# Banded attention scores from 64-row fp32 products to stacked single-pass halves, with a trip through DRAM

**Trace summary.** One profiled execution on the slowest core, in us unless ns is written; L12 is line 12 of the kernel. 1 busy time (PEld: TensorE's weight loads), 2 busy tenths in 40 slices (PEclk: granted clock), 3 DMA queues, 4 the chain that ended last, 5 costly groups with the idle time before them and its releaser, 6 DMA issues.

```text
span 2587.0 us, 33189 instructions
## 1 busy us (share of the span) xinstructions
PE 2482.1 (96%) x13182; PEld 2079.7 (80%) x13182; DVE 991.7 (38%) x1474; ACT 723.0 (28%) x1147; POOL 689.0 (27%) x423
## 2 busy tenths in 40 slices
PE   7999998799989999999999999999999999999997
PEld 5777776699967788888888887888888788887886
DVE  4155633545443421311312235113333353557533
ACT  4134354222321200100101121135444113655022
POOL 2211111343322333433333332311111231111321
PEclk8999998799989999999999998999999999999998
DMA  5211111322331111111111112633441346424422
GB/s 188 96 33 50 33 51 65 74 56 56 119 136 43 34 50 47 49 49 49 49 49 49 49 49 91 219 94 94 115 114 42 133 156 162 116 80 147 146 90 90
DMA packets 247261, 220.54 MB, mean 85 GB/s; under 512 B 42513, under 2 KB 219447, under 8 KB 245608
## 3 DMA queue, kind: packets, MB, share of 16 engines
q1 hardware_dynamic: 225416, 164.36, 22.3%
q10 hardware_dynamic: 21728, 54.57, 5.9%
HBM read 161.12 MB, written 59.87 MB: 85 GB/s over the span
## 4 chain that ended last, share of the span: by engine, by line
PE 93%; DVE 2%; DMA 1%; ACT 1%; POOL 0%; issue 0%; POOLq 0%; ACTq 0%; DVEq 0%; SPq 0%; PEldq 0%; PEld 0%
PE PS L282 40%; PE PS L301 18%; PE PS L1770 4%; PE PS L2420 3%; PE PS L418 3%; PE PS L1725 3%; PE PS L1976 2%; PE PS L632 2%; PE PS L1268 2%; PE PS L1262 2%; PE PS L653 1%; PE PS L1965 1%; PE PS L2259 1%; PE PS L1279 1%; PE PS L641 1%; PE PS L410 1%
## 5 line engine op out<-in xcount | busy, mean ns | idle before, releaser
L253 POOL CAST Wh<-Wraw 128x1024 fp32r<-128x1024 f32 x145 | 151.7, 1046 | 1518.5 <-PE PS L282 643.1
L255 POOL TENSOR_TENSOR Wl<-Wraw,Wh 128x1024 fp32r<-128x1024 f32 x145 | 377.6, 2604 | 20.9
L1644 ACT ACTIVATE rbuf<-PS 128x1024 f32<-128x1024 f32 x32 | 32.9, 1028 | 495.3 <-PE PS L282 484.8
L282 PE MATMUL PS<-Fh,Wh 128*128 128x512 f32 x512 | 157.6, 389 | 0.0
L282 PE MATMUL PS<-Fl,Wh 128*128 128x512 f32 x512 | 157.6, 389 | 0.0
L282 PE MATMUL PS<-Fh,Wl 128*128 128x512 f32 x512 | 157.6, 389 | 0.0
L282 PE MATMUL PS<-XAh,Wh 128*128 128x512 f32 x440 | 140.2, 400 | 8.8 <-POOL Wl L255 6.0
L301 PE MATMUL PS<-XAh,Wh 128*128 128x512 f32 x328 | 136.0, 415 | 2.1 <-POOL Wl L255 2.1
L282 PE MATMUL PS<-XAl,Wh 128*128 128x512 f32 x440 | 136.6, 392 | 0.0
L282 PE MATMUL PS<-XAh,Wl 128*128 128x512 f32 x440 | 136.4, 391 | 0.0
L301 PE MATMUL PS<-XAl,Wh 128*128 128x512 f32 x328 | 135.7, 414 | 0.0
(11 more groups left out here) (429 smaller groups left out, 5419.2 us busy)
## 6 DMA issues: line engine op xcount, KB each, us to landing
Wraw<-in_w_in SPq DMA_DIRECT2D x67, 512.0 KB, 4.1
Wraw<-in_w_ffn_in SPq DMA_DIRECT2D x32, 512.0 KB, 4.0
Wraw<-in_w_ffn_out SPq DMA_DIRECT2D x32, 512.0 KB, 4.0
x_scr<-hT SPq DMA_DIRECT2D x2, 4096.0 KB, 14.2
Wraw<-in_w_out SPq DMA_DIRECT2D x16, 512.0 KB, 4.1
gate_scr<-gbuf ACTq DMA_DIRECT2D x16, 512.0 KB, 2.7
gin<-gate_scr ACTq DMA_DIRECT2D x8, 1024.0 KB, 7.1
xtok<-in_x SPq DMA_DIRECT2D x4, 1024.0 KB, 8.5
```

The lines of the kernel that those rows point to most:

```text
L253: pool.tensor_copy(Wh[:, slot], Wraw[:, slot])
L255: pool.tensor_tensor(Wl[:, slot], Wraw[:, slot], Wh[:, slot].bitcast(F32), ALU.subtract).then_inc(w_ready, 1)
L282: mm = pe.matmul(PS[:, 2 * slot + b, :], w[:, slot, k], x[:, b * 512:(b + 1) * 512], start=(c == 0 and m == 0), stop=(c == len(xs) - 1 and ...
```

**Old kernel.**

| what | number |
| --- | --- |
| measured time, median | 2589.55 us |
| span of the profiled execution | 2587.0 us |
| TensorE matmul, busy | 2482.1 us, 96% |
| VectorE / ScalarE / GpSimd, busy | 38% / 28% / 27% |
| TensorE, 40 to 120 us | 77.5 of 80 us busy, granted clock 1.00 |
| TensorE, 120 to 400 us | 280.0 of 280 us busy, granted clock 1.00 |
| VectorE / ScalarE, 200 to 300 us | 60.6 / 40.7 of 100 us busy |
| first and last score matmul start | 103.8 us, 405.6 us |
| score matmuls (L632), busy | 54.5 us in 128 records |
| copy of a projected tile into attT (L691) / a 1024-column VectorE operation on it (L392), mean | 1.03 us / 1.28 us |
| wait of the value transposes (L617) for that copy | 1.1 us |
| unit to unit (score product to score product) in the window shown below | 253.95 to 258.93 us |

**Task.**

```python
def _windowed_gqa(q, k, v, bias, in_window, sink):
    ...
    qb = q.reshape(B, nb, BLOCK, ATTN_KV_HEADS, ATTN_GROUP, ATTN_HEAD_DIM)
    kb, vb = _band(k), _band(v)
    scores = jnp.einsum("bnqkgd,bnskd->bnkgqs", qb, kb).astype(jnp.float32) * (ATTN_HEAD_DIM ** -0.5)
    scores = scores + bias.reshape(ATTN_KV_HEADS, ATTN_GROUP, BLOCK, 3 * BLOCK)[None, None]
    ...
    probs = jax.nn.softmax(jnp.concatenate([scores, sink_col], axis=-1), axis=-1)[..., :-1]
    out = jnp.einsum("bnkgqs,bnskd->bnqkgd", probs.astype(v.dtype), vb)
    return out.reshape(B, S, ATTN_Q)

def first_block(...):
    ...
    xn = _rmsnorm(h, norm_mix_w[l])
    proj = xn @ w_in[l]
    q_a, k_a, v_a, qkv_g, z_g, a_g, b_g = jnp.split(proj, SPLIT_POINTS, axis=-1)
    attn = _windowed_gqa(...)
    gdn = _gdn_mixer(...)
```

**Change tried.** Every query and key tile is split on its way out of PSUM into a high part (ScalarE) and a low part (VectorE), both are stored in DRAM, and the stacked forms are read back. `bq` holds for each head the high part of its 64 channels on rows 0 to 63 and the low part on rows 64 to 127, for one block of queries, in two buffers. `bk` holds the key high part on both row halves, and the key low part on both row halves. A score is two single-pass fp32r products of 128 rows, accumulated. The key tile is projected first, then the four query tiles, then the values. Loads of a block's queries are put between the weight loads on SyncE's queue. Several semaphores are merged to make room for the new ones (not shown).

```diff
-        attT = sb("attT", [P, 6, S], F32, R + 48)
+        bst_h, bst_l = sb("bst_h", [P, 2, S], F32R, R + 16), sb("bst_l", [P, 2, S], F32R, R + 24)
+        vT = sb("vT", [P, S], F32, R + 32)
+        bk = sb("bk", [P, 2, 2, S], F32R, R + 48)
+        bq = sb("bq", [P, 2, H8, P], F32R, R + 64)
+        bq_scr, bk_scr = dram("bq_scr", [2, 4, P, S]), dram("bk_scr", [2, P, S])
...
         def sp_phase1(sp):
...
             sp.wait_ge(line_sb, 1)
             sp.dma_start(line_one, line[:]).then_inc(line_out, 16)
-            load_group(sp, N_ATT + 4, 2, a["w_in"], 512, loop=False)
+            sp.wait_ge(bs_out[0], 32)
+            load_keys(sp)
+            sp.wait_ge(w_ready, 3)
+            load_q(sp, 4)
+            load_group(sp, N_ATT + 5, 1, a["w_in"], 640, loop=False)
...
             sp.dma_start(bias[:], ...).then_inc(bias_in, 16)
-            load_group(sp, N_CONV + 1, 1, a["w_in"], QKV0 + P, loop=False)
-            load_group(sp, N_CONV + 2, 14, a["w_in"], QKV0 + 2 * P)
-            load_tile(sp, N_AB, N_AB % 2, cols(a["w_in"], AB0, 16)).then_inc(w_in[N_AB % 2], 16)
+            sp.wait_ge(bs_out[0], 96)
+            sp.wait_ge(bs_out[1], 64)
+            load_queries(sp, 0)
+            todo = [((f - 2.5) * UW / len(BAND_FILL), "tile", f) for f in range(1, len(BAND_FILL))]
+            todo += [(H8 * (n - 1), "queries", n) for n in range(1, NT)]
+            for _, what, x in sorted(todo):
+                if what == "queries":
+                    if x >= 2:
+                        sp.wait_ge(w_s, H8 * (x - 1))
+                    load_queries(sp, x)
+                else:
+                    n = N_CONV + x
+                    load_tile(sp, n, n % 2, cols(a["w_in"], QKV0 + x * P, P if n < N_AB else 16)).then_inc(w_in[n % 2], 16)
+
+        def load_keys(sp):
+            for half in range(2):
+                sp.dma_start(bk[HD * half:HD * half + HD].bitcast(F32), bk_scr.rearrange("x (v p) t -> p x v t", p=HD)
+                             ).then_inc(table_in, 16)
+
+        def load_queries(sp, n):
+            for half in range(2):
+                for v in range(2):
+                    src = bq_scr[half, :, HD * v:HD * v + HD, n * P:(n + 1) * P].rearrange("j p c -> p j c")
+                    sp.dma_start(bq[HD * half:HD * half + HD, n % 2, 4 * v:4 * v + 4].bitcast(F32), src
+                                 ).then_inc(bq_in[n % 2], 16)
...
             def scores(u):
                 n, h = divmod(u, H8)
                 lo, hi, _, _ = band(n)
-                rows_ = slice(HD * (h // 4), HD * (h // 4) + HD)
+                if u == 0:
+                    pe.wait_ge(table_in, 64)
+                if h == 0:
+                    pe.wait_ge(bq_in[n % 2], 64 * (n // 2 + 1))
                 if u >= 2:
                     pe.wait_ge(w_red, u - 1)
-                pe.matmul(PS[:, 2 + u % 2, 0:(hi - lo) * P], attT[rows_, h % 4, n * P:(n + 1) * P],
-                          attT[rows_, 4, lo * P:hi * P], start=True, stop=True).then_inc(w_s, 1)
+                for x in range(2):
+                    mm = pe.matmul(PS[:, 2 + u % 2, 0:(hi - lo) * P], bq[:, n % 2, h], bk[:, x, h // 4, lo * P:hi * P],
+                                   start=(x == 0), stop=(x == 1))
+                mm.then_inc(w_s, 1)
...
         def act_phase1(act):
...
-            for j in range(6):
-                act.wait_ge(mm_done, j + 1)
-                act.activation(attT[:, j], pair(j % 2), ACT.Copy, scale=-0.125 if j < 4 else 1.0).then_inc(ps_free, 1)
-                if j == 1:
+            for n in range(5):
+                act.wait_ge(mm_done, n + 1)
+                if n >= 2:
+                    act.wait_ge(bs_out[n % 2], 32 * (n // 2))
+                act.activation(bst_h[:, n % 2], pair(n % 2), ACT.Copy, scale=-0.125 if n else 1.0).then_inc(bs_hi, 1)
+                act.wait_ge(bs_hi, n + 1)
+                act.wait_ge(bs_lo, n + 1)
+                for half, x in enumerate((bst_h, bst_l)):
+                    act.dma_start(bq_scr[half, n - 1] if n else bk_scr[half], x[:, n % 2].bitcast(F32)
+                                  ).then_inc(bs_out[n % 2], 16)
+                if n == 1:
                     act.wait_ge(line_ps, 1)
                     act.activation(line[:], PS[0:H8, 4, :], ACT.Copy).then_inc(line_sb, 1)
+            act.wait_ge(mm_done, 6)
+            act.activation(vT[:], pair(1), ACT.Copy).then_inc(ps_free, 1)
...
         def dve_phase1(dve):
...
+            for n in range(5):
+                dve.wait_ge(bs_hi, n + 1)
+                dve.scalar_tensor_tensor(bst_l[:, n % 2], pair(n % 2), -0.125 if n else 1.0, bst_h[:, n % 2].bitcast(F32),
+                                         ALU.mult, ALU.subtract).then_inc(bs_lo, 1)
+                dve.wait_ge(bs_lo, n + 1)
+                dve.sem_inc(ps_free, 1)
```

More of the change, by code:

```diff
@@ L244, in landed @@
         def landed(n):
-            return 16 * (n // 2 - 1)
+            return 16 * (n // 2 - 1 - (n % 2 == 0))
         def split_slot(pool, n, landed, slot):
@@ L423, in build @@
         const_in, vec_in, x_in = sem("const_in"), sem("vec_in"), [sem(f"x_in{i}") for i in range(4)]
-        par_in, eps_ok = sem("par_in"), mixer_sem("eps_ok")
+        par_in, filled = sem("par_in"), mixer_sem("filled")
         xT_done, xT_act, xT_dve = sem("xT_done"), sem("xT_act"), sem("xT_dve")
-        pv_psum, setup_done = sem("pv_psum"), sem("setup_done")
-        spill, x_back, store_in = sem("spill"), sem("x_back"), sem("store_in")
+        pv_psum = sem("pv_psum")
+        spill, x_back = sem("spill"), sem("x_back")
         x_scr = dram("x_scr", [P, KT, S])
@@ L433, in build, with load_q @@
         q_view = a["w_in"][:, 0:512].rearrange("(k p) (a j f) -> a j p k f", p=P, a=2, f=HD)
-        q_in = [sem(f"q_in{j}") for j in range(4)]
-        def load_q(sp, j):
+        q_in = [sem(f"q_in{slot}") for slot in range(2)]
+        def load_q(sp, n):
             for half in range(2):
-                sp.dma_start(Wraw[:, j % 2, :, half * HD:(half + 1) * HD], q_view[half, j]).then_inc(q_in[j], 16)
+                if n == 0:
+                    dst, src = Wraw[:, 0, 4 * half:4 * half + 4], cols(a["w_in"], 512)[:, 4 * half:4 * half + 4]
+                else:
+                    dst, src = Wraw[:, n % 2, :, half * HD:(half + 1) * HD], q_view[half, n - 1]
+                sp.dma_start(dst, src).then_inc(q_in[n % 2], 16)
         def sp_phase0(sp):
@@ L490, in act_phase0 @@
                 if half:
-                    act.wait_ge(eps_ok, 1)
+                    act.wait_ge(filled, 1)
                     act.activation(ss[:, 0:NT], ss[:, 0:NT], ACT.Sqrt, scale=1.0 / D, bias=eps[:, 0:1]).then_inc(root_done, 1)
@@ L500, in dve_phase0 @@
             dve.memset(eps[:, 0:1], EPS)
-            dve.memset(eps[:, 1:2], SUBLN_EPS).then_inc(eps_ok, 1)
+            dve.memset(eps[:, 1:2], SUBLN_EPS).then_inc(filled, 1)
             for g in BY_DVE:
@@ L515, in build @@
         Craw = sb("Craw", [P, 12, S], F32, R)
-        attT = sb("attT", [P, 6, S], F32, R + 48)
+        bst_h, bst_l = sb("bst_h", [P, 2, S], F32R, R + 16), sb("bst_l", [P, 2, S], F32R, R + 24)
[3 more added lines that the diff above has]
+        bq_scr, bk_scr = dram("bq_scr", [2, 4, P, S]), dram("bk_scr", [2, P, S])
+        bs_hi, bs_lo = mixer_sem("band_stacked_hi"), mixer_sem("band_stacked_lo")
+        bs_out = [mixer_sem(f"band_stacked_out{i}") for i in range(2)]
+        bq_in = [mixer_sem(f"band_queries_in{i}") for i in range(2)]
         cpad = [sb("cpad0", [P, S + 4], F32, R + 72), sb("cpad1", [P, S + 4], F32, 27)]
@@ L529, in build @@
         att_h, att_l = dram("att_h", [P, 4, S]), dram("att_l", [P, 4, S])
-        oh_in, relb_ok, line_ps, line_sb, line_out, bias_in = [mixer_sem(x) for x in (
-            "oh_in", "relb_ok", "line_ps", "line_sb", "line_out", "bias_in")]
+        table_in, line_ps, line_sb, line_out, bias_in = [mixer_sem(x) for x in (
+            "table_then_keys_in", "line_ps", "line_sb", "line_out", "bias_in")]
         att_out, w_hi = mixer_sem("att_out"), mixer_sem("band_hi")
@@ L555, in sp_phase1 @@
         def sp_phase1(sp):
-            sp.dma_start(onehot[:], a["consts"][0:33, C_OH:C_OH + 512]).then_inc(oh_in, 16)
-            sp.dma_start(relb[0:32, :], a["rel_bias"]).then_inc(oh_in, 16)
+            sp.dma_start(onehot[:], a["consts"][0:33, C_OH:C_OH + 512]).then_inc(table_in, 16)
+            sp.dma_start(relb[0:32, :], a["rel_bias"]).then_inc(table_in, 16)
             sp.dma_start(x_scr, hT[:]).then_inc(spill, 16)
-            for j in range(2, 4):
-                sp.wait_ge(w_ready, j - 1)
-                load_q(sp, j)
+            for n in range(2, 4):
+                sp.wait_ge(w_ready, n - 1)
+                load_q(sp, n)
             sp.wait_ge(line_sb, 1)
             sp.dma_start(line_one, line[:]).then_inc(line_out, 16)
-            load_group(sp, N_ATT + 4, 2, a["w_in"], 512, loop=False)
+            sp.wait_ge(bs_out[0], 32)
```

(37 more changed lines are left out.)

**Forecast.** TensorE was taken to bound the banded attention; 22.6 us saved in 48 units plus 4 us in 16 made 26.6 us, less 1 us charged for the DRAM trip, giving 2564 us, range 2558 to 2574.

**After the run.** The edit saved 1.4% of the run time.

The kernel takes 2554.87 us (median of 4 runs, 2551.39 to 2556.25) against 2589.16 us before in the same comparison: a ratio of 0.9864, 95% interval 0.985 to 0.9878. It is faster by 34.3 us, where 25 us had been forecast (2564 us, with 2558 as the lower end of the range).

What follows compares the result with a forecast made beforehand.

Steps and rivals of the forecast that it cites:

- the last query tile's trip through DRAM: Before the first scores: 9 to 12 us exposed, beside the 11 us value projection, eviction wait and transposes; charged 1 us.
- the rival of late loads in every block: Query and weight loads 4 us late in all eight blocks, clock lowered: over 30 us, about 2594 us; slower given 0.05.
- the price of the two fp32 passes: Middle-block score: 0.84 us on TensorE against about 0.37 us for two single-pass products, saving 0.47 us in 48 units.
- the 0.34 us step behind it: On TensorE after a middle block's score: taken as unchanged, 0.34 us in both kernels.

**Why the prediction came out too small.**

The change replaced each of 64 fp32 score products on 64 rows by two single-pass products on 128 rows, and fed them through DRAM. Measured: 2554.87 us against 2589.16 us, 34.3 us less. Predicted: 2564 us.

- **Main cause of the measured gain.** The stretch that holds the scores shrank from 301.8 to 263.1 us, 38.7 us. Two things make it, the row count a little more than half. With the scores on 128 rows but still in fp32 the stretch was 280.5 us: the row count alone gives 21.3 us. With the scores in single passes but still on 64 rows it was 284.5 us: the format alone gives 17.3 us. Their sum, 38.6 us, is within 0.1 us of what both together give. Counted from the kernel after, where only the score products differ, the parts are the same: 21.4 us for the row count and 17.4 us for the format.
- **How the row count costs time.** In the kernel before the load of a 64-row score's weights starts at 253.95 us together with the score, and the next load at 254.79 us together with the next product, after 0.55 us without a load. With 128 rows the loads start ahead of their matmuls, by 0.03 and 0.18 us. With 64-row scores in single passes they start together again. Much of the price lies outside the score: between the single-pass scores on 64 and on 128 rows the value products in front take 0.70 us from start to start and not 0.59, the score 0.55 and not 0.44, the fill product behind 0.34 and not 0.22. Over 64 units the row count costs 21.3 us, 0.33 us each. The price is measured. That the late weight loads are its cause is a reading of the traces, and no run has 64-row products in a long row of their own, so whether the change of row count costs the time or each 64-row product does is not shown; the neighbours' 0.11 and 0.12 us speak for the change.
- **What the Trainium skill says of it.** The Trainium skill states on its page TensorEngine Tiling (Array Packing), under Key Properties, that changing the tiling mode, as between full rows and 64-row tiles, drains TensorE. These traces are in keeping with that, at 0.33 us for the 64-row products of one score between 128-row ones; the drain itself stands in no view.
- **The right part.** TensorE bounds this stretch, and what a unit saves there reaches the end: the scores' stretch less the later start is 33.2 us of the 34.3. The fill work was always ready, the value projection covered the last query tile's trip through DRAM, and TensorE was never idle for a query load, so the rival of late loads in every block did not come about. The trip had little to spare: with the single-pass scores on 64 rows TensorE waited 0.3 us for a query load, once.
- **The step that failed.** The prediction took the 0.84 us between the start of a score and the start of the next product for the price of the two fp32 passes, set 0.37 us against it, and left the 0.34 us step behind it in both kernels. That gave 26.6 us. The change from 64 to 128 rows had no term in that sum. But the 0.84 us hold part of its price: the score and the step behind it, 1.18 us together, took 0.93 us with 128-row scores still in fp32. And the step did not stay: with 64-row single-pass scores it was still 0.34 us, with 128-row ones 0.22 us. The 0.71 us of the value products in front, which the sum does not touch, fell to 0.59 us. The format, to which the whole 26.6 us had been put down, was worth 17.3 us, and the row count 21.3 us.
- **The mis-sized term.** For the trip through DRAM 1 us was charged at the start, for the last query tile's own way. The first score came 5.5 us later, and by another way: SyncE loaded the last query tile's weights behind the wait for the stored keys and behind the key loads, so TensorE stood for 4.2 us, and the granted clock was then at its lower level, 1.2 GHz, for some 2 us and averaged 0.75 in the 2 us after that. With those weights loaded ahead of the keys the wait was gone, the clock stayed up, the first score started at 103.1 us instead of 109.3, and the kernel took 2550.57 us (2545.54 to 2551.56, against 2551.39 to 2556.25 with the order as changed; whether the whole kernel gains is not settled by these). This error went against the gain and by luck hid part of the other one: without it the forecast would have been further off.

**What to carry to other kernels.**

Where products of 64 rows stand between products of 128 rows on TensorE, look at the start-to-start times of their neighbours and at the idle time of the weight loads behind them, not only at the product's own records: here the neighbours carried much of the price, and bringing the row count to 128 was worth somewhat more than leaving fp32 (21.3 us against 17.3). When a price is read from the distance between two instructions that differ in more than one way, say which of the differences it is set down to. And when a new wait goes into a DMA queue, ask which load behind it some other engine is going to need first.

**What had not been expected.**

A 64-row product of the same two single passes was slower than one of 128 rows: 1.59 us against 1.25 us for a unit's values, score and first fill product, at half the rows. And the two effects added up almost to the tenth of a microsecond (21.3 + 17.3 = 38.6 against 38.7). The single-pass pair on 128 rows took 0.44 us to the start of the next product, where 0.37 us had been reckoned from the recorded durations. And in fp32 on 128 rows the product behind a score took 0.53 us to the next, longer than the 0.34 us behind a 64-row score, although the whole stretch was shorter: start-to-start times of single terms can shift between neighbours, and their sum is the safer reading.
